# Building the attention's bias table by padded rows instead of by skewed query columns

**Profiler page.** One profiled execution on the slowest core, in us unless ns is written; L12 is line 12 of the kernel. 1 busy time (PEld: TensorE's weight loads), 2 busy tenths in 40 slices (PEclk: granted clock), 3 DMA queues, 4 the chain that ended last, 5 costly groups with the idle time before them and its releaser, 6 DMA issues.

```text
span 1771.9 us, 36069 instructions
## 1 busy us (share of the span) xinstructions
PE 1568.8 (89%) x14568; PEld 1171.0 (66%) x14568; DVE 676.9 (38%) x1123; ACT 472.3 (27%) x812; POOL 540.0 (30%) x495
## 2 busy tenths in 40 slices
PE   2799999999979999999989960999999999999960
PEld 1667786777768787878868860567667666766630
DVE  1846544555553344353227652111111111111118
ACT  1445553344541120111012100122222222222213
POOL 4512224233342323333212103222323223223231
PEclk8899999999989999999999975999999999999985
DMA  9460012222124324431305138499999999979745
GB/s 311 128 230 25 24 44 81 69 71 75 45 66 121 98 90 125 153 102 36 101 25 169 47 144 325 141 398 399 402 400 400 400 399 401 400 275 401 278 133 218
DMA packets 178130, 343.18 MB, mean 194 GB/s; under 512 B 31120, under 2 KB 99232, under 8 KB 178032
## 3 DMA queue, kind: packets, MB, share of 16 engines
q1 hardware_dynamic: 145056, 281.97, 43.3%
q0 software_dynamic: 24256, 42.96, 7.3%
q10 hardware_dynamic: 8720, 16.80, 3.0%
HBM read 310.69 MB, written 30.84 MB: 193 GB/s over the span
## 4 chain that ended last, share of the span: by engine, by line
PE 81%; DVE 10%; DMA 4%; issue 2%; ACT 1%; POOL 1%; SPq 0%; DVEq 0%; ACTq 0%; POOLq 0%
PE ps L790 27%; PE ps L1030 20%; PE ps L1041 10%; PE ps L959 7%; PE ps L984 5%; PE ps L830 2%; PE ps L1020 2%; PE ps L857 2%; PE ps L883 1%; PE ps L918 1%; PE ps L929 1%; DVE act L1674 1%; DMA ada<-in_ada_w 1%; PE ps L991 1%; DMA ada_g<-in_ada_w 1%
## 5 line engine op out<-in xcount | busy, mean ns | idle before, releaser
L1030 PE MATMUL ps<-w_exp,xT 128*32 128x256 f32 x6272 | 360.2, 381 | 0.0
L1030 PEld LDWEIGHTS ps<-w_exp,xT 128*32 128x32 f32 x6272 | 249.0, 110 | 92.8 <-issue 4.3
L790 PE MATMUL ps<-u_hi,w_hi 128*128 128x512 f32 x768 | 309.3, 403 | 0.6 <-ACT lx L1130 0.6
L790 PE MATMUL ps<-u_hi,w_lo 128*128 128x512 f32 x768 | 300.2, 391 | 0.0
L790 PE MATMUL ps<-u_lo,w_hi 128*128 128x512 f32 x768 | 300.0, 391 | 0.0
L1041 PE MATMUL ps<-w_exp,actT 128*32 128x256 f32 x3136 | 189.4, 381 | 0.0
L593 POOL CAST w_hi<-w_raw 128x1024 fp32r<-128x1024 f32 x48 | 60.6, 1264 | 396.4 <-PE ps L790 202.5
L1674 DVE TENSOR_TENSOR act<-act,ps 64x256 f32<-64x256 f32 x98 | 41.6, 425 | 345.9 <-ACT act L1298 344.4
L702 POOL DMA_INDIRECT xg<-d_u,tok_cur x100 | 100.3, 1003 | 233.9 <-PE ps L1014 217.7
L790 PEld LDWEIGHTS ps<-u_hi,w_hi 128*128 128x128 f32 x768 | 145.2, 189 | 38.2 <-issue 10.4
L790 PEld LDWEIGHTS ps<-u_hi,w_lo 128*128 128x128 f32 x768 | 144.7, 188 | 31.0
(11 more groups left out here) (249 smaller groups left out, 2050.1 us busy)
## 6 DMA issues: line engine op xcount, KB each, us to landing
w_exp<-in_w_exp_gate SPq DMA_DIRECT2D x32, 2048.0 KB
w_exp<-in_w_exp_up SPq DMA_DIRECT2D x32, 2048.0 KB
w_exp<-in_w_exp_down SPq DMA_DIRECT2D x32, 2048.0 KB
ada_g<-in_ada_w ACTq DMA_DIRECT2D x32, 512.0 KB, 3.8
d_y<-yb POOLq DMA_DIRECT2D x98, 128.0 KB
w_raw<-in_w_in SPq DMA_DIRECT2D x24, 512.0 KB, 4.1
w_raw<-in_w_branch_gate SPq DMA_DIRECT2D x24, 512.0 KB, 4.1
bias<-d_table SPq DMA_DIRECT2D x48, 192.0 KB
```

Source lines behind the costliest of these rows:

```text
L790: ins = pe.matmul(ps[:, 5 + h, :], a[par][:, kc, :], b[:, kc, HF[h]], start=(n == 1), stop=(n == MM))
L1030: last = pe.matmul(ps[CAP * n:CAP * (n + 1), 2 + h, 0:QT], x, w[n // 2][:, off:off + QT], start=(kc == 0), stop=(kc == KC - 1))
```

**Timings so far.**

| | before |
|---|---|
| time, median of 3 runs | 1771.41 us (1766.09 to 1773.65) |
| profiled execution: time, span | 1773.65 us, 1771.9 us |
| TensorE matmul busy | 1568.8 us (89%) |
| VectorE, ScalarE, GpSimd busy | 676.9, 472.3, 540.0 us |
| chain that ended last | TensorE 81%, VectorE 10%, DMA 4% |
| stretch 45 to 90 us: TensorE, VectorE, GpSimd busy, DMA | 33.97, 38.52, 24.89 us, 130 GB/s |
| stretch 90 to 135 us: the same | 42.22, 22.01, 6.52 us, 217 GB/s |
| stretch 135 to 180 us: the same | 45.00, 25.75, 14.02 us, 24 GB/s |

**Reference program.**

```python
row_bias_idx = rs + jnp.arange(kr) - r + (NA_WIN_ROWS - 1)
bias = rpb[:, row_bias_idx[:, None, None], col_bias_idx[None, :, :]]     # rpb: (8 heads, 15, 31)
...
s = jnp.einsum('bwhd,brwjhd->bhwrj', q_r, k_win).astype(jnp.float32) * scale + bias[None]
p = jax.nn.softmax(s.reshape(B, H, GRID_W, kr * kc), axis=-1)
```

**Modification.** The table is built with 4 heads x 23 padded rows on 92 partitions, in two halves of four heads, instead of 8 heads x 16 query columns on 128 partitions. The shift by query column is now an access pattern with overlapping reads (stride 1 over columns, stride 1 over keys) of the padded tile in SBUF; the passage through DRAM is gone. The mask is one row of 1,536 values, broadcast to 92 partitions by its load, and placed where the normalised input was, so its load waits for the transposes. The second half is built after the split of job 3, and after the stores of the first half, whose tile it takes over. The relative biases come in by 8 loads instead of one, and the table goes out by 8 stores, in pieces of 32 elements, instead of 3 with 736 contiguous elements on each partition.

```diff
--- before.py
+++ after.py
@@ -151,10 +151,9 @@
         w_raw = [at(f"w_raw{i}", 171 + 4 * i, [P, KC, P]) for i in range(2)]
         w_hi = [at(f"w_hi{i}", 179 + 4 * i, [P, KC, P], f32r) for i in range(2)]
         w_lo = [at(f"w_lo{i}", 187 + 4 * i, [P, KC, P], f32r) for i in range(2)]
-        rpb_pad = at("rpb_pad", 161.25, [HEADS, PADR, PADC])
-        skew = at("skew", 161.25, [P, PADR, PADC])
-        table = at("table", 100, [P, KINDS, PADR, KW])
-        colmask = at("colmask", 204, [P, KINDS, KW])
+        rpb_pad = at("rpb_pad", 204, [4 * PADR, 2, PADC])
+        table = at("table", 100, [4 * PADR, KINDS * QC, KW])
+        colmask = at("colmask", 106, [4 * PADR, KINDS * QC, KW])
 
         t_cos = at("t_cos", 128, [P, TT // 2, HALF])
         t_sin = at("t_sin", 136, [P, TT // 2, HALF])
@@ -280,7 +279,6 @@
         ps = ctx.enter_context(nc.psum_tensor("ps", [P, 8, HALF], f32))
 
 
-        d_rpb = nc.dram_tensor("d_rpb", (HEADS, PADR * PADC), f32, kind="Internal")
         d_table = nc.dram_tensor("d_table", (HEADS, KINDS, QC, PADR, KW), f32, kind="Internal")
         d_mod = nc.dram_tensor("d_mod", (4, D), f32, kind="Internal").ap()
         d_u2 = nc.dram_tensor("d_u2", (T, D), f32, kind="Internal").ap()
@@ -302,8 +300,8 @@
         vt_ps, vt_evac = sem("vt_ps"), sem("vt_evac")
         s_ps, s_biased, p_exp, p_ready, pt_ps, pt_ready, o_ps, y_ready = (sem("at_" + n) for n in (
             "s_ps", "s_biased", "p_exp", "p_ready", "pt_ps", "pt_ready", "o_ps", "y_ready"))
-        rpb_set, rpb_in, rpb_out, ld_skew, table_set, st_table, bias_ready = (sem(n) for n in (
-            "rpb_set", "rpb_in", "rpb_out", "ld_skew", "table_set", "st_table", "bias_ready"))
+        rpb_set, rpb_in, ld_mask, table_set, st_table, bias_ready = (sem(n) for n in (
+            "rpb_set", "rpb_in", "ld_mask", "table_set", "st_table", "bias_ready"))
         ld_bias = [sem(f"ld_bias{i}") for i in range(3)]
         bd_zero, ld_bd, ld_chan, ld_dft = sem("bd_zero"), sem("ld_bd"), sem("ld_chan"), sem("ld_dft")
         lam_act, lam_in, decay_ready = (sem(n) for n in ("lam_act", "lam_in", "decay_ready"))
@@ -416,21 +414,16 @@
             load_job(2, *FIRST_JOBS[2])
 
             sp.wait_ge(rpb_set, 1)
-            sp.dma_start(rpb_pad[:, 4:4 + NREL, QC:QC + RELC], na_rpb[0]).then_inc(rpb_in, 16)
-            sp.dma_start(colmask[:].rearrange("p a b -> p (a b)"), k_colmask).then_inc(ld_skew, 16)
-            sp.wait_ge(rpb_in, 16)
-            sp.dma_start(d_rpb.ap(), rpb_pad[:].rearrange("p a b -> p (a b)")).then_inc(rpb_out, 16)
-            sp.wait_ge(rpb_out, 16)
-            run = PADR * PADC - QC
-            src = bass.AP(d_rpb, 0, [[PADR * PADC, HEADS], [1, QC], [1, run]])
-            sp.dma_start(skew[:].rearrange("p a b -> p (a b)")[:, 0:run], src).then_inc(ld_skew, 16)
-
-            def store_table():
-
-                sp.wait_ge(table_set, 1)
-                for kind in range(KINDS):
-                    dst = bass.AP(d_table, kind * QC * PADR * KW, [[KINDS * QC * PADR * KW, HEADS], [PADR * KW, QC], [1, PADR * KW]])
-                    sp.dma_start(dst, table[:, kind].rearrange("p a b -> p (a b)")).then_inc(st_table, 16)
+            for head in range(HEADS):
+                p0 = head % 4 * PADR + 4
+                sp.dma_start(rpb_pad[p0:p0 + NREL, head // 4, QC:QC + RELC], na_rpb[0, head]).then_inc(rpb_in, 16)
+
+            def store_table(g):
+
+                sp.wait_ge(table_set, g + 1)
+                for i in range(4):
+                    dst = d_table.ap()[4 * g + i].rearrange("k i r c -> r (k i) c")
+                    sp.dma_start(dst, table[i * PADR:(i + 1) * PADR]).then_inc(st_table, 16)
 
             def load_bias(n):
 
@@ -456,17 +449,19 @@
             sp.dma_start(t_cos[:], k_cos.rearrange("(t p) n -> p t n", p=P)).then_inc(ld_dft, 16)
             sp.dma_start(t_sin[:], k_sin.rearrange("(t p) n -> p t n", p=P)).then_inc(ld_dft, 16)
             load_job(3, *FIRST_JOBS[3])
+            sp.wait_ge(xt_ps, 2 * KC)
+            sp.dma_start(colmask[:].rearrange("p a b -> p (a b)"), k_colmask.partition_broadcast(4 * PADR)).then_inc(ld_mask, 16)
             for k in range(4, PRO):
                 load_job(k, *FIRST_JOBS[k])
-                if k == 4:
-                    store_table()
+                if k < 6:
+                    store_table(k - 4)
             jobs = [job for pair_jobs in FILL for job in pair_jobs]
             load_job(PRO, *jobs[0])
             load_job(PRO + 1, *jobs[1])
             sp.wait_ge(f_done, 4)
             for h in range(2):
                 sp.wait_ge(st_y[h], 16)
-            sp.wait_ge(st_table, 16 * KINDS)
+            sp.wait_ge(st_table, 16 * HEADS)
             for n in range(3):
                 load_bias(n)
             load_job(PRO + 2, *jobs[2])
@@ -606,14 +601,15 @@
                 pool.wait_ge(u_hi_ready, n + 1)
                 pool.tensor_tensor(u_lo[:, kc, HF[th]], u_full[n % 4][:], u_hi[:, kc, HF[th]].bitcast(f32), SUB).then_inc(u_lo_odd, 1)
 
-            def build_table():
-
-                pool.wait_ge(ld_skew, 32)
-                pool.wait_ge(xt_ps, 2 * KC)
+            def build_table(g):
+
+                if g:
+                    pool.wait_ge(st_table, 16 * 4)
                 for kind in range(KINDS):
-                    c0 = QC - 8 * kind
-                    mask = colmask[:, kind, :].unsqueeze(1).to_broadcast([P, PADR, KW])
-                    ins = pool.tensor_tensor(table[:, kind], skew[:, :, c0:c0 + KW], mask, ADD)
+                    v = rpb_pad[:, g, QC - 8 * kind:QC - 8 * kind + KW]
+                    shifted = bass.AP(v.tensor, v.offset, [v.ap[0], [1, QC], [1, KW]])
+                    own = slice(kind * QC, (kind + 1) * QC)
+                    ins = pool.tensor_tensor(table[:, own, :], shifted, colmask[:, own, :], ADD)
                     if kind == KINDS - 1:
                         ins.then_inc(table_set, 1)
                     else:
@@ -628,7 +624,9 @@
 
             pool.wait_ge(ld_const, 16 * 5)
             split(2, 0, 32, 2)
-            build_table()
+            pool.wait_ge(rpb_in, 16 * HEADS)
+            pool.wait_ge(ld_mask, 16)
+            build_table(0)
 
             pool.wait_ge(zero_set, 1)
             spare = (NPAIR - NE) // 2 * PAIR
@@ -640,6 +638,7 @@
                 split(k, k % 2, 16 * (k // 2 + 1), 2 * k - 2)
 
             split_job(3)
+            build_table(1)
             for k in range(4, PRO):
                 split_job(k)
             for n in range(3):
@@ -1120,7 +1119,7 @@
                 elif kind == V:
 
                     if k < PRO:
-                        sc.wait_ge(st_table, 16 * KINDS)
+                        sc.wait_ge(st_table, 16 * HEADS)
                     rows = slice(QR * h, QR * (h + 1))
                     inner = bass.AP(src.tensor, src.offset + COL0[1], [src.ap[0], [COL0[2] - COL0[1], 2], [GRID_W, QR], [1, KW]])
                     sc.activation(vT[:, 1:3, rows, :], inner, ACT.Copy)
@@ -1728,7 +1727,7 @@
     f = lambda a: np.ascontiguousarray(a, dtype=np.float32)
     return {
         "k_ident": f(np.eye(P)),
-        "k_colmask": f(np.tile(colmask.transpose(1, 0, 2).reshape(QC, -1), (HEADS, 1))),
+        "k_colmask": f(colmask.reshape(-1)),
         "k_rowmask": f(rowmask),
         "k_before": f(np.triu(np.ones((P, P)), 1)),
         "k_chan": f(np.concatenate([np.cos(chan), np.sin(chan)], 1) / np.sqrt(P)),
```

**Estimate beforehand.** VectorE was taken to bound the span where the change acts, TensorE waiting behind it. Savings of 1.5 and 0.5 us, with the second half free, made 2 us off: 1,769.5 us, between 1,763 and 1,777.

**Effect.** The kernel now needs 2.6% more time.

| | before | after |
|---|---|---|
| time, median of 4 runs | 1768.75 us (1765.51 to 1773.65) | 1816.03 us (1813.20 to 1817.93) |
| ratio, 95% interval | | 1.0264 (1.0232 to 1.0295) |
| span of the profiled execution | 1771.9 us | 1815.1 us |

The kernel became slower by 2.6%, 47.3 us; the prediction was 1,769.5 us, with a range up to 1,777. The two profiled executions lie 43.2 us apart in their spans. The lines after sit one to seven lines higher in the program than before (L790 is now L789, the stores' L433 is now L426).

What follows compares the result with a forecast made beforehand.

Steps and rivals of the forecast that it cites:

- The drain of the stores: First half's stores to the table in DRAM, ahead of job 4's split: 4,416 pieces expected to take about 25 us.
- the way to the other side: GpSimd waits for first stores before splitting job 4: 60 us, split ending near 151, kernel 1,783 us; slower by over 0.5%: 0.08.
- The second half: 3.7 us of GpSimd additions after the next split, inside 19.98 us where GpSimd idles; their cost should vanish.
- Zeros: 8 MB going out at the same time as the stores, named within the slower path; no separate size given.
- The additions of the first half: Three GpSimd table additions of 512 instead of 736 elements: 3.7 us for 5.24, so TensorE starts 1.5 us sooner.
- the mask's load: 565 KB load following the transposes; should land before 78.7 us, judged by the 5.6 us of a 1,024 KB load.
- TensorE's wait ahead of the first gate matmuls: 6.10 us at the end of VectorE's chain, before gate matmuls start at 92.78; TensorE to start 1.5 us sooner.
- the last conv operation: Takes 3.24 us beside GpSimd's subtraction of the next split; moved earlier it may partly escape, for 0.5 us more.
- a multiplication beside GpSimd's first addition: VectorE operation of 8 elements a partition, said to take as long as that table addition, 1.71 us.
- the gain: Sum of 1.5 us from shorter table additions and 0.5 us from the last conv operation: 2 us off.

**Why the prediction was wrong.**

**Main cause.** The new stores take the bias table out in 23 rows of 48 pieces of 128 bytes, and such a store ran at 10.9 GB/s, at the rate of about one of the 16 DMA engines: 12.9 us a store and over 50 us for four, while the DMA share of the core stood at 0.10. Two things waited for this: GpSimd, which builds the second half only after the first half's stores (67.80 us) and splits the weights of job 4 behind it, and the weight loads, which are issued behind the stores on SyncE. TensorE stood still 31.5 and 13.3 us, and the kernel took 47.3 us longer. With 24 rows in place of 23, and pieces of the same size, the kernel took 1762.64 us against 1768.70 for the kernel before and 1816.03 for the changed one; with 24 rows in the table but 23 in each store it took 1817.32 us, and with each 23-row store issued as 16 rows and 7 rows 1768.14 us, both against 1771.45 for the kernel before.

By the Trainium skill, page DMA: Bandwidth & Descriptors, section Why a DMA increments its semaphore by 16 and not by 1, a transfer is spread over the largest number of engines up to 16 that divides the slowest dimension of both its sides: 1 for 23 rows, 12 for 24. The runs agree: 10.9 GB/s with 23 rows, 130 to 156 GB/s with 24, and a DMA share of 0.06, one sixteenth, when the 23 rows are written as pieces of 6,144 bytes. That it is exactly one engine for the 128-byte pieces, and which, no run here shows.

**The drain of the stores: the step that failed.** The prediction took 4,416 small pieces to need about 25 us, from eight loads with 2,048 pieces of 256 bytes. It counted pieces and not how a transfer spreads; those loads have 64 rows each, the stores 23. The same stores took 53.2 us with no zeros beside them (sent out later), and 76.8 us in the changed kernel, where the zeros added 23.6. The prediction had named this path as the way to the other side, with 60 us for the pieces, the split of job 4 near 151 us and 1,783 us in all, and gave a slower kernel a chance of 0.08. For the first half the path was right, and the size too small even there: the first drain was 76.8 us, the split of job 4 ended at 165.3, and TensorE's first wait was 31.5 us.

**The second half: missed altogether.** The prediction said that its cost should vanish, as GpSimd idles there 20 us. It priced the additions (3.46 us, forecast 3.7) and not the stores and loads that follow them. The second four stores hold SyncE 38.24 us ahead of the load of job 6's weights, which lands 16.45 us after its issue, at 216.7; TensorE's second wait, 13.3 us, comes from this. It was missing from the 1,783 us too. That the loss does not need GpSimd's wait for the stores is shown by the kernel in which the second half had a tile of its own and GpSimd waited for no store: it took 1813.03 us, with TensorE waiting 12.7 and 28.5 us for weights that were loaded behind the stores.

**Zeros.** The prediction named 8 MB of zeros beside the stores as a danger. They were part of the loss: with the zeros sent out later the kernel took 1793.35 us, 1.4% more than before, so about half of the loss stays without them.

**The additions and the convolution.** The additions of the first half took 3.53 us instead of 5.24, close to the 3.7 forecast, and they started as the split ahead of them ended, so neither the mask's load nor the new loads of the biases held them up. VectorE's chain ended earlier, and TensorE's wait ahead of the first gate matmuls fell from 6.10 to 2.33 us, with the last conv operation at 2.03 instead of 3.24 us; with 24 rows it was 0.49 us. The VectorE operation that the prediction calls a multiplication beside GpSimd's first addition is itself an addition (L1382); the working does not hang on it. The prediction had put the gain at 2 us, too small: it was 3.8 in the changed kernel and 5.6 with 24 rows. Without the stall the change gains a little: with 24 rows the kernel took 6.1 us less than before (ratio 0.9964, 0.9946 to 0.9983), with the stores split into 16 and 7 rows 3.3 us less, an interval that reaches no change (0.9977, 0.9951 to 1.0002).

**Size of the pieces.** It matters too: with 23 rows in a store, 6,144-byte pieces moved at 27 GB/s where 128-byte pieces moved at 10.9. Stores of 6,144-byte pieces write the table in another layout and so give the attention wrong biases; with them the kernel took 1765.13 us in its one run, and TensorE waited 0.83 us. So either a row count that spreads over more engines or larger pieces was enough here; the stall came only with both 23 rows and small pieces.

**What to carry to other kernels.**

Before a DMA is priced, look at the number of its rows as well as at its bytes and pieces: 23 rows in a store were 12 to 14 times slower here than 24, and one padding row (or a split into 16 and 7) removed the stall. A low DMA share beside a DMA that takes long is the sign of this: it stood at 0.10 here, and at 1.01 while the zeros went out. And a slow store costs more than its own waiter: ask what is issued behind it in the same queue, as the weight loads were here, since a second tile frees only the engine that waited for the first (3 of 47 us here, within the spread of the runs).

**What the runs showed of the hardware.**

- Stores from SBUF to DRAM, issued by SyncE. One store of 1,104 pieces of 128 bytes on 23 rows: 12.94 us, 11.7 ns a piece, 10.9 GB/s, DMA share 0.10. Four stores of 1,152 such pieces on 24 rows: about 4 us, 130 to 156 GB/s. Stores of 23 pieces of 6,144 bytes on 23 rows: 27 GB/s, DMA share 0.06.
- The issuing engine is held as well: the queue accepted the next store of 23 rows only every 12.9 us, and four stores held SyncE 61.83 us beside the zeros; with 24 rows the four took 3.51 us.
- The zeros slowed the stores: four stores took 53.2 us without them and 76.8 us beside 8 MB of zeros.
- After an idle time of 31.5 us and one of 13.3 us the granted clock stood at 0.5 of full speed (1.2 GHz); the first half job after them took 1.1 and 3.1 us longer than before.
- A VectorE addition of 8 elements a partition (L1382 before, L1381 after) took 1.71 us beside a GpSimd addition of 736 elements, and 1.12 us beside one of 512 (1.18 us); another of the same size, started at 75.70 us in the kernel after, just ahead of GpSimd's next operation, took 0.17 us. So here it lasted about as long as its neighbour. By the Trainium skill, page SBUF — State Buffer, section Who interferes with whom, VectorE with two SBUF inputs and GpSimd share a port that one holds for a whole instruction; these rows agree.
